# Gate and up projections as seven half-size products, and a separate down projection

## What was changed

Gate and up of one feed-forward tile are taken as one block product. The weights of a set are a 2×2 block matrix (gate over up, first half of the model channels beside the second), the activations another (first and second half of channels, first and second half of tokens), so eight block products give gate and up for all tokens. The change makes them from seven products of sums of blocks, with 4 k-steps and 544 tokens (two matmuls of 272 columns) each. The seven activation operands are made once per FFN (GpSimd takes the differences, ScalarE and VectorE split them) and stay in SBUF. For every one of the 22 sets VectorE makes four sums of weight blocks, and combines the seven results (`u2`, `u4`, `c22`, `c21`, gate halves). The operands take the room of `xT`, so x is stored to DRAM by the stage before and loaded again; each set's activations are stored to DRAM (`a_kept`). The down projection is a second phase: it loads the activations, splits them, and adds over 8, 6 and 8 feed-forward tiles in PSUM before each drain, where before it was 2. The output projection ahead of each FFN becomes `residual_stage`, which also squares seven of the eight x tiles for the norm.

Cut to its core:

```diff
+H2 = TOK // 2
+QC = H2 // 2
+KH = KT // 2
+HALF = KH * P
+B11, T1, T2, B21, T3, B22, T4 = range(7)
+PRODUCTS = 7
+SLOT = (0, 2, 3, 1, 4, 5, 6)
+PAIR = (0, 1, 2, 0, 3, 2, 3)
+FRESH = (True, True, True, False, True, True, False)
...
+            for n in range(KT):
+                sp.wait_ge(evacuated, NC3 * (n + 1))
+                sp.dma_start(x_saved[:, n, :], xT[:, n, :]).then_inc(saved[n], 16)
+                if n + 4 < KT:
+                    load(n + 4)
+                elif n + 4 < KT + 2:
+                    sp.wait_ge(w_lo_ready, n + 2)
+                    nxt.load(sp, n + 4 - KT)
+            sp.wait_ge(saved[KT - 1], 16)
...
+            def square(n):
+                act.wait_ge(evacuated, NC3 * (n + 1))
+                if n >= 2:
+                    act.wait_ge(sq_added, max(1, n - 2))
+                nc.scalar.activation(sq[n % 2], xT[:, n, :], ACT.Square).then_inc(squared, 1)
+            def scale(n):
+                act.wait_ge(saved[n], 16)
+                act.wait_ge(squared, n + 1)
+                nc.scalar.activation(xT[:, n, :], xT[:, n, :], ACT.Copy, scale=gain[:, n:n + 1]).then_inc(scaled, 1)
...
-            def wide(n, j, free, with_norm=False):
-                pe.wait_ge(w_lo_ready, n)
-                for c, (a, w) in enumerate(CHUNKS):
-                    if with_norm and c == NC3 - 1:
-                        N.sum_columns(nc, pe)
-                    free(3 * j + c)
-                    for k in range(KT):
-                        for q, (part, m) in enumerate(W.parts(j)):
-                            last = nc.tensor.matmul(banks[3 * j + c][:, 0:w], part[:, k * P:(k + 1) * P],
-                                                    x_parts[m][:, k, a:a + w],
-                                                    start=(k == 0 and q == 0), stop=(k == KT - 1 and q == 2))
-                    last.then_inc(products, 1)
...
+    SLABS = ((0, 8), (8, 6), (14, 8))
+    OUTS = (3, 6, 7, 0, 1, 2, 4, 5)
+    LATE_OUTS = {0: "act", 1: "act", 2: "act", 4: "stored", 5: "stored"}
+    tiles = [(s, o) for s in range(len(SLABS)) for o in OUTS]
+    HOLD = 14
+    KEPT = 6
...
+            def load_set(n):
+                sp.wait_ge(w_lo_ready, w_count(n - 1, A_S4))
+                sp.dma_start(W.as_tile(0), gu[n]).then_inc(w_loaded[0], 16)
+                sp.wait_ge(w_lo_ready, w_count(n - 1, A_22))
+                sp.dma_start(W.as_tile(1), gu[FT + n]).then_inc(w_loaded[1], 16)
+            def store_act(n):
+                sp.wait_ge(act_ready, 2 * n + 2)
+                sp.dma_start(a_kept[n, :, 0:H2], a0).then_inc(act_stored, 16)
+                sp.dma_start(a_kept[n, :, H2:TOK], a1).then_inc(act_stored, 16)
...
+            load_set(1)
+            sp.wait_ge(products, PRODUCTS)
+            sp.dma_start(xT[:, :, 0:H2], x_saved[:, :, 0:H2]).then_inc(x_early, 16)
+            for o in range(KT):
+                if o not in LATE_OUTS:
+                    sp.dma_start(xT[:, o, H2:TOK], x_saved[:, o, H2:TOK]).then_inc(x_early, 16)
+            with sp.Fori(1, LAST) as r:
+                load_set(r + 1)
+                store_act(r - 1)
+            sp.wait_ge(w_lo_ready, w_count(LAST, A_S4))
+            load_down(0)
+            sp.wait_ge(w_lo_ready, w_count(LAST, A_22))
+            load_down(1)
+            store_act(LAST - 1)
...
+        def _(pool):
+            def take(out, a, b, made):
+                nc.gpsimd.tensor_tensor(out, a, b, ALU.subtract).then_inc(made, 1)
+            low, high = lambda k: xT[:, k, 0:H2], lambda k: xT[:, k, H2:TOK]
+            for k in range(KH):
+                pool.wait_ge(xw_lo, KH * B11 + k + 1)
+                take(low(k), high(k), low(k), t_made)
...
+            for k in range(KH):
+                pool.wait_ge(xw_lo, KH * T1 + k + 1)
+                if k == KH - 1:
+                    pool.wait_ge(last_scaled, 1)
+                take(low(k), high(k + KH), low(k), t_made)
+            for k in range(KH):
+                pool.wait_ge(t_made, k + 1)
+                take(high(k), high(k + KH), high(k), t_made)
+            for k in range(KH):
+                pool.wait_ge(xw_lo, KH * B21 + k + 1)
+                pool.wait_ge(t_made, KH + k + 1)
+                take(low(k + KH), low(k + KH), low(k), t_made)
...
+            def sum_1(n):
+                if isinstance(n, int) and n == 0:
+                    dve.wait_ge(own.loaded[1], 16)
+                else:
+                    dve.wait_ge(w_loaded[1], 16 * n)
+                nc.vector.tensor_tensor(E[:, :], A21, A22, ALU.add).then_inc(w_sums, 1)
...
+            def finish(n):
+                dve.wait_ge(s1_ready, n + 1)
+                nc.vector.tensor_tensor(g1, g1, rows[:, H2:TOK], ALU.mult).then_inc(s1_scaled, 1)
+                combine(c21, u2[:, :], 3, PRODUCTS * n + 7, c21_ready)
+                dve.wait_ge(s1_scaled, n + 1)
+                if not (isinstance(n, int) and n == 0):
+                    dve.wait_ge(act_stored, 32 * n)
+                nc.vector.tensor_tensor(a1, g1, c22, ALU.mult).then_inc(act_ready, 1)
+                dve.wait_ge(s0_scaled, n + 1)
+                dve.wait_ge(c21_ready, n + 1)
+                nc.vector.tensor_tensor(a0, g0[:, :], c21, ALU.mult).then_inc(act_ready, 1)
+            def prepare(n):
+                sum_1(n + 1)
+                w_low(n + 1, 2, A_S1, E[:, :])
+                sum_3(n + 1)
+                sum_2(n + 1)
+                make_u2(n)
+                make_u4(n)
+                w_low(n + 1, 3, A_S2, E[:, :])
+                make_g0(n)
+                low_1(n + 1)
+                sum_4(n + 1)
+                make_c22(n)
+                w_low(n + 1, 4, A_S3, A21)
+                make_g1(n)
+                scale_s0(n)
+                w_low(n + 1, 5, A_S4, A12)
...
+                finish(r - 1)
+                w_low(r, 6, A_22, A22)
+                prepare(r)
...
+            for q in range(2, len(tiles)):
+                drain(q - 2)
+                down_low(q)
+                if q - 2 < KEPT:
+                    act_low(8 + q - 2)
+                if 0 <= q - 10 < 8:
+                    act_low(HOLD + q - 10)
...
+            FREE = {0: g0_ready, 1: u4_ready, 2: c12_ready, 4: c21_ready}
+            FREE_NOW = {3: t_ready, 5: u2_ready, 6: c22_ready}
+            def product(n, p, first):
+                if not (first and NEEDS[p] == A_1):
+                    pe.wait_ge(w_lo_ready, w_count(n, NEEDS[p]))
+                if p in FREE and not first:
+                    pe.wait_ge(FREE[p], n)
+                if p in FREE_NOW:
+                    pe.wait_ge(FREE_NOW[p], n + 1)
+                w_hi, w_lo = w_parts(SLOT[p])
+                for k in range(KH):
+                    if first:
+                        pe.wait_ge(xw_lo, KH * p + k + 1)
+                    for c in range(2):
+                        for j, (w, x) in enumerate(((w_hi, xh), (w_hi, xl), (w_lo, xh))):
+                            last = nc.tensor.matmul(bank(2 * PAIR[p] + c)[:, 0:QC], w[:, k * P:(k + 1) * P],
+                                                    x_op(x, p, k)[:, c * QC:(c + 1) * QC],
+                                                    start=FRESH[p] and k == 0 and j == 0, stop=k == KH - 1 and j == 2,
+                                                    skip_group_check=True)
+                last.then_inc(products, 1)
...
+            with pe.Fori(1, FT) as r:
+                for p in range(PRODUCTS):
+                    product(r, p, False)
+            for q, (s, o) in enumerate(tiles):
+                k0, nk = SLABS[s]
+                pe.wait_ge(d_lo_ready, q + 1)
+                if q == 0:
+                    pe.wait_ge(g0_ready, FT)
+                    pe.wait_ge(u4_ready, FT)
+                if q == 1:
+                    pe.wait_ge(c12_ready, FT)
+                if q % len(OUTS) == 0 and s:
+                    pe.wait_ge(a_lo_ready, k0 + nk)
+                steps = [(c, k) for c in range(NC3) for k in range(nk)] if q else [(c, k) for k in range(nk) for c in range(NC3)]
+                for c, k in steps:
+                    a, w = CHUNKS[c]
+                    if q == 0 and c == 0:
+                        pe.wait_ge(a_lo_ready, k + 1)
+                    if q >= 2 and k == 0:
+                        pe.wait_ge(drained, NC3 * (q - 2) + c + 1)
+                    h = hold(k0 + k)
+                    for j, (part, x) in enumerate(((W.hi, xh), (W.hi, xl), (W.lo, xh))):
+                        last = nc.tensor.matmul(bank(NC3 * (q % 2) + c)[:, 0:w], part[:, q % 2, k * P:(k + 1) * P],
+                                                x_act(x, h)[:, a:a + w],
+                                                start=(k == 0 and j == 0), stop=(k == nk - 1 and j == 2))
+                    if k == nk - 1:
+                        last.then_inc(d_products, 1)
```

More of the change, by code:

```diff
@@ L313, in _, with load @@
         def _(sp):
[L314 to L317, removed]
+            def load(n):
```

(289 more changed lines are left out.)

377 lines of the change are left out of this document (165 added, 212 removed).

## What the kernel has to compute

```python
def rms_norm(x, g):
    xf = x.astype(jnp.float32)
    y = xf * lax.rsqrt(jnp.mean(xf * xf, axis=-1, keepdims=True) + EPS)
    return (y * g.astype(jnp.float32)).astype(x.dtype)

def swiglu(h, w_gu, w_down):
    gate, up = jnp.split(h @ w_gu, 2, axis=-1)
    return (jax.nn.silu(gate) * up) @ w_down
...
        xp = xp + mp          # the mixer's output (attention in layer 0, gMLP in layer 1)
        xs = xs + ms
        xp = xp + swiglu(rms_norm(xp, norm_ffn[i]), ffn_w_gu[i], ffn_w_down[i])
        xs = xs + swiglu(rms_norm(xs, norm_ffn[i]), ffn_w_gu[i], ffn_w_down[i])
```

## Baseline

| what | value |
|---|---|
| time, median of 3 runs | 2763.2 us (2762.16 to 2763.76) |
| the profiled execution's own time | 2780.99 us |
| its span in the profile | 2779.1 us |
| granted TensorE clock, mean | 0.98 |
| TensorE matmul busy (PE) | 2668.1 us, 96% of the span |
| TensorE weight load busy (PEld) | 2556.4 us, 92% |
| VectorE busy (DVE) | 1399.5 us, 50% |
| ScalarE busy (ACT) | 869.5 us, 31% |
| GpSimd busy (POOL) | 108.4 us, 4% |
| 512 KB load of one gate or up weight tile, issue to landing | 3.9 us |

### Its profile

One profiled execution on the slowest core, in us unless ns is written; L12 is line 12 of the kernel. 1 busy time (PEld: TensorE's weight loads), 2 busy tenths in 40 slices (PEclk: granted clock), 3 DMA queues, 4 the chain that ended last, 5 costly groups with the idle time before them and its releaser, 6 DMA issues. The chain is left out here.

```text
span 2779.1 us, 44766 instructions
## 1 busy us (share of the span) xinstructions
PE 2668.1 (96%) x17331; PEld 2556.4 (92%) x17362; DVE 1399.5 (50%) x2797; ACT 869.5 (31%) x1501; POOL 108.4 (4%) x135
## 2 busy tenths in 40 slices
PE   7899888899999999999999989999999999999998
PEld 7799856677999999999999989989999999999998
DVE  6667776776444444444444454342544444444444
ACT  5567586575232111111111141230411111111111
POOL 1300123100000000000000000000000000000000
PEclk9899999999999999999999999999999999999999
DMA  5313389700111111111111111111111111111111
GB/s 194 88 39 97 117 340 379 278 1 1 39 38 46 46 38 45 45 45 45 44 39 45 46 31 46 39 35 46 39 41 42 46 45 45 45 44 39 45 45 72
DMA packets 183340, 197.43 MB, mean 71 GB/s; under 512 B 14456, under 2 KB 155002, under 8 KB 175037
## 3 DMA queue, kind: packets, MB, share of 16 engines
q1 hardware_dynamic: 171373, 120.40, 14.3%
q0 software_dynamic: 11776, 75.50, 7.3%
q10 hardware_dynamic: 80, 0.02, 0.0%
HBM read 184.17 MB, written 11.73 MB: 70 GB/s over the span
## 5 line engine op out<-in xcount | busy, mean ns | idle before, releaser
L579 DVE TENSOR_TENSOR trunk_xT<-ffn_acc,trunk_xT 128x364 f32<-128x364 f32 x528 | 272.9, 533 | 162.8 <-PE ffn_acc L647 162.7
L647 PE MATMUL ffn_acc<-ffn_act_hi,trunk_w_hi 128*128 128x364 f32 (+1 forms) x1056 | 345.7, 327 | 3.5 <-DVE ffn_act_lo L545 3.5
L647 PE MATMUL ffn_acc<-ffn_act_lo,trunk_w_hi 128*128 128x364 f32 (+1 forms) x1056 | 347.3, 329 | 0.0
L647 PE MATMUL ffn_acc<-ffn_act_hi,trunk_w_lo 128*128 128x364 f32 (+1 forms) x1056 | 345.5, 327 | 0.0
L635 PE MATMUL ffn_acc<-ffn1x_x_hi,trunk_w_hi 128*128 128x364 f32 (+1 forms) x1032 | 339.7, 329 | 1.2 <-DVE ffn_norm_tmp L553 1.2
L635 PE MATMUL ffn_acc<-ffn0x_x_hi,trunk_w_hi 128*128 128x364 f32 (+1 forms) x1032 | 338.4, 328 | 1.2 <-DVE ffn_norm_tmp L553 1.2
L635 PE MATMUL ffn_acc<-ffn1x_x_hi,trunk_w_lo 128*128 128x364 f32 (+1 forms) x1032 | 339.4, 329 | 0.0
L635 PE MATMUL ffn_acc<-ffn1x_x_lo,trunk_w_hi 128*128 128x364 f32 (+1 forms) x1032 | 339.0, 329 | 0.0
L635 PE MATMUL ffn_acc<-ffn0x_x_hi,trunk_w_lo 128*128 128x364 f32 (+1 forms) x1032 | 338.3, 328 | 0.0
L635 PE MATMUL ffn_acc<-ffn0x_x_lo,trunk_w_hi 128*128 128x364 f32 (+1 forms) x1032 | 338.0, 328 | 0.0
L494 ACT ACTIVATE trunk_w_hi<-trunk_w_raw 128x1024 fp32r<-128x1024 f32 x130 | 136.7, 1052 | 415.1 <-PE ffn_acc L647 415.1
(11 more groups left out here) (444 smaller groups left out, 5037.6 us busy)
## 6 DMA issues: line engine op xcount, KB each, us to landing
trunk_w_raw<-in_ffn_w_gu SPq DMA_DIRECT2D x88, 512.0 KB, 3.9
trunk_w_raw<-in_ffn_w_down SPq DMA_DIRECT2D x44, 512.0 KB, 3.7
trunk_w_raw<-in_sg_w_in SPq DMA_DIRECT2D x16, 512.0 KB, 4.1
attxm_w_raw<-in_att_w_in SPq DMA_DIRECT2D x14, 512.0 KB, 5.6
search_row_buf<-r_kept SPq DMA_DIRECT2D x10, 512.0 KB, 3.7
x_kept<-x_xT SPq DMA_DIRECT2D x8, 544.0 KB
trunk_xT<-x_kept SPq DMA_DIRECT2D x8, 544.0 KB, 8.7
att_proj<-in_x_prompt SPq DMA_DIRECT2D x8, 512.0 KB, 7.6
```

The lines of the kernel that those rows point to most:

```text
L579: nc.vector.tensor_tensor(xT[:, o, a:a + w], banks[e % 6][:, 0:w], xT[:, o, a:a + w], ALU.add).then_inc(drained, 1)
L647: last = nc.tensor.matmul(banks[e % 6][:, 0:w], part[:, t * 512 + o * P:t * 512 + (o + 1) * P], (a_hi, a_lo)[m][:, t, a:a + w], start=(t = ...
```

## On the chip

Faster: a run takes 1.7% less time than it did.

The change made the kernel faster: 2718.68 us (median of 4 runs, 2716.18 to 2720.2) against 2763.48 us, a ratio of 0.9833 with a 95% interval of 0.9816 to 0.9850. That is 44.8 us, where 87 were forecast. The one of before took 2780.99 us, 17.5 us over its median, and 11.8 us of the difference between the two traces lies ahead of the first changed stage (its first matmul starts at 714.0 us before and at 702.2 us after). So the two spans, 2779.1 and 2717.8 us, are not compared; stages are.

The account below looks back on a forecast made before the run. TensorE was taken to set the pace in both FFNs. From 2763 us, minus 132 (gate and up), plus 13 (VectorE's cycle) and 30 (starts, phase changes, last slabs) gave 2674; predicted 2676 us, range 2645 to 2725.

Parts of the forecast that it names:

- The narrower matmul: Gate and up matmuls: 0.124 us a step at 272 columns, a set 20.8 us instead of 23.8, 132 us saved over 44 sets.
- The case in which the narrow matmul kept a step of 0.165 us: Gate and up, bound by weight load: a set takes 27.7 us, about 2965 us in all; slower given 0.07.
- VectorE's cycle in the loop: Loop over sets: VectorE's work and weight-load wait, 20 to 21.5 us against TensorE's 20.8; 0.3 us a set, 13 us.
- The start of each FFN: First set: 28 operand splits on VectorE starve TensorE and lower its clock; 10 us more than before for each FFN.
- The last slab and the change of phase: Down projection's last slab, tiles split just ahead of use, and the phase change: another 5 us each time.

## Afterwards

### Why the prediction was right in direction and gave twice the gain

The forecast was 2676 us, 87 us less than before; 2718.7 us came, 44.8 us less. The main cause of the measured outcome is that gate and up take seven half-size products instead of eight. In the FFN loop TensorE runs without a stop before and after the change, and a set of weights went from 23.8 us to 21.2 us. With one of the products computed twice, in 21 of the 22 sets of each FFN, the kernel took 2839.8 us, 121 us more than with seven and 74 us more than the kernel before. The rest of the change takes more than half of that back. By the two traces, for both FFNs: the eighth product is worth 133 us (24 matmuls of 0.1261 us in 44 sets), the narrower matmuls cost 16 us (192 of them would take 24.2 us a set, against 23.8), the stops, the lower clock and what else lies between the matmuls cost 67 us more than before, and the stages ahead of the FFNs 3 us. That leaves 48 us, where the medians show 44.8.

Point by point, for one FFN, in which the forecast's sum was a gain of 44.5 us and the trace shows 23.7 in the first and 26.9 in the second:

- **The narrower matmul.** I scaled the step with the columns alone and took 0.124 us at 272 columns; the trace has 0.1261 us (a set of 168 in 21.18 us). Both widths have about the same time on top of columns divided by 2.4 GHz, 13 and 14 ns, and a half-size product pays it for fewer columns. Gate and up gave back 58.5 us per FFN in place of 66. The mechanism was right, the term about an eighth too large. The case in which the narrow matmul kept a step of 0.165 us, bound by its weight load, did not come. The page "TensorE: Matmul & The Clock Gate" of the Trainium skill (section "Wait — 56ns, not 53.3ns?") gives a step of columns over the clock plus about 2.5 ns at full clock; for 272 columns that would be an estimated 115.8 ns. This trace, in which every matmul has a weight load of its own, does not agree, with 126.1 ns.
- **VectorE's cycle in the loop.** I took 0.3 us a set for the chain through the weight load. It cost nothing: VectorE was busy for 69 of 100 us in the loop, waited 4.6 us a set for its load (83.0 us in 18 waits, between 900 and 1290 us) and still 1.6 us a set for TensorE's products (30.5 us in 19 waits), so it was in time. This term, 6.5 us per FFN, was a miss to the safe side, and it is luck that it nearly cancels the 7.5 us of the term before.
- **The start of each FFN.** This is the step that failed. I took 10 us more than before. The gate and up phase of FFN 0 lasted 38.6 us longer than its matmuls at full clock; the whole FFN before had only 13.5 us beyond its own, so the start got at least 25.1 us dearer. I counted VectorE's work at its short durations, about 28 us. But while GpSimd subtracted, from 804 to 836 us, four splits took 4.96 us in place of 2.62, and a weight split 1.84 in place of 0.68; from its first weight sum to its last operand split VectorE took 44.3 us. With the subtractions on VectorE, which gives it more work, this was 36.1 us and the kernel took 2706.9 us. And I did not see that the reload of 3.1 MB of x is queued ahead of the weights of set 2: VectorE waited 11.6 us and TensorE 5.0 us for it. With the reload in eleven pieces the kernel took 2703.7 us. TensorE's stops in the start, 20.1 us after its first matmul, came with a granted clock of 0.82 over 76 us, an estimated 14 us more.
- **The last slab and the change of phase.** I took 5 us; the down phase had 10.0 us beyond its matmuls, 3.5 of them the wait before the next stage that was there before too, so 6.5. The late split was as foreseen (a stop of 3.7 us), and the granted clock of 0.96 over the 40 us around it cost an estimated 1.6 us on top: with the splits done earlier the kernel took 2707.4 us, and the phase was 5.4 us shorter.
- **What the forecast left out.** The stages ahead of the FFNs got 1.5 and 1.4 us longer.

With all three costs taken out the kernel took 2674.7 us, ratio 0.9686 to the kernel before, 41.6 us less than the change on the same chip. So most of the expected gain that did not come had gone there. That the time then meets the forecast is partly luck, since the forecast had already allowed 30 us for the starts and the last slabs and 13 us for VectorE's cycle. What is left at the start of each FFN, VectorE's work of 28 operand splits, 16 subtractions and the weights' sums, was not tried.

### What to carry to other kernels

When a rewrite saves arithmetic in a loop that TensorE fills, count the loop and its entrance apart: here the loop gave 2.7 us a set, and the first sets took back some 40% of it (at least 25.1 of 58.5 us per FFN). Price the entrance with engines working at the same time, since an operation's duration with its neighbours idle can be half of what it takes beside them (2.62 against 4.96 us here), and look for large transfers with distant deadlines ahead of small ones that are needed next. A long stop of TensorE can be paid twice, as idle time and at the lower clock after it: around the stop of 3.7 us the granted clock was 0.96 over 40 us, while in the 40 us with a stop of only 0.7 us, at the start of the down phase, it stayed at 1.00.

### What the runs showed of the hardware

- VectorE's f32 `tensor_tensor` with both inputs in SBUF is slower while GpSimd runs its own: 1.24 us against 0.66 us for 544 columns, 1.84 against 0.68 for 512. With GpSimd's subtractions taken away, all of them had the short time. GpSimd took 1.77 us for 544 columns at the time; its time without VectorE was not measured, so whether it is slowed too is not shown. The page "SBUF — State Buffer" of the Trainium skill (section "Who interferes with whom") says that a VectorE instruction with two SBUF inputs contends with a GpSimd instruction that reads SBUF. The trace agrees: 4.96 us for four against 2.62 us.
- A full-clock step of the `float32r` matmul took 0.1261 us at 272 columns and 0.1655 us at 364 and 360, 13 to 14 ns over columns divided by 2.4 GHz. At the lower clock, after a stop, it took 0.227 us at 272 columns (ten steps from 805.24 to 807.51 us), which is columns divided by 1.2 GHz.
- While TensorE starved, the granted clock was 0.82 over the first 76 us of the FFN, between its levels of 1.2 and 2.4 GHz as a mean, and 1.00 in the loop.
